# Routing ranks taken from the running-sum product, and expert counts carried by a small transfer

## The chip, the cores and the metric

The kernel runs on one core of one Trainium2 chip. The metric is the device time of one execution in microseconds (us), lower is better. The engines are named as in the profile: PE (TensorE, matrix products; PEld is its loading of weights), DVE (VectorE), ACT (ScalarE), POOL (GpSimd), SP (SyncE, which here only issues transfers).

## The reference, cut to what matters

One layer of a streaming encoder is computed for 4096 prompt tokens and 128 sample tokens: a norm, one input projection, a Mamba-2 group beside a gated MLP group, an output projection, and then a mixture of experts. In 128-token tiles that is 33 tiles, and all arithmetic is float32. The change touches two small pieces of it.

```
a_dt = dtr * a.reshape(G, R)
a_cs = jnp.cumsum(a_dt, axis=-1)               # 8 heads, running sum over the tokens of a chunk
...
g_sel = jnp.argmax(g_logits, axis=-1)          # one of 4 groups
top_val, top_idx = lax.top_k(e_sel_logits, 2)  # two of the 8 experts in it
expert_idx = (g_sel[:, None] * EXPERTS_PER_GROUP + top_idx)
order = jnp.argsort(flat_e)                    # tokens sorted by expert, 32 experts
counts = jnp.bincount(flat_e, length=N_EXPERTS)
```

The kernel has no sort. A token's place in its expert's list is the number of earlier tokens that picked the expert, its rank. For a tile of 128 tokens with a 0/1 matrix of picks (128 tokens x 32 experts) the ranks are a triangular matrix times the picks, plus what the earlier tiles counted. The running sums of the Mamba part are a triangular matrix times `adt` (128 tokens x 8 heads).

## The kernel before

All engines run programs written out by hand, each in its own fixed order, and meet only at semaphores (`wait_ge`, `then_inc`). Phase 1 goes over turns i = 0 to 33 (`over_tiles`). Turn i finishes tile i (state products, output projection, residual) and starts tile i+1 (input projection); in it tile i-1 is routed. So turn i picks the experts of tile i-1. Turn 31 (`to_sample`) is followed by the sample turn 32 and the end turn 33, and then comes phase 2, in which blocks of 128 listed tokens go through the experts; the first blocks of three experts (`EARLY`) are gathered already at the end of turn 31 from the lists as they are then.

PE in turn i: the projections `va`, the products of tile i (`pe_ydiag`, `pe_states`), `vb`, the channels `xa`, the rank products (`pe_rank`), the channels `xb`, in even turns `pe_mix_pair`, then `u`, the running sums (`pe_front_sums`), `z`, `pe_front_channels` and the output projection in three parts (`pe_out`). `pe_rank` makes two products with 32 columns: strict triangle times picks (ranks inside the tile) and ones times picks (the tile's counts on all partitions).

DVE in turn i: `dve_h2`, gate and state of tile i, `dve_route` (experts of tile i-1, ends with the picks `oh[:, 2, :]`), norms, then `dve_slots` (weights and list places of tile i-1), `dve_turn_rows`, `dve_mixed`, `dve_conv` and `dve_front` for tile i+1. `dve_slots` adds the tile's ranks to `carry` [128 x 32], adds the counts to `carry`, and hands the places to POOL, whose `pool_scatter` writes 2 x 128 entries into the list in DRAM. `carry` starts at the first place of each expert's list.

`dve_front` copies the running sums out of PSUM (L847), and SP's `sp_sums` stores them to DRAM and loads them back on all partitions (`dec<-running_sums`). Meanwhile DVE turns rows (L935 to L939) and then waits for that load at L860.

At the end of turn 31 SP waits for the lists of the first 31 tiles (`scattered`), loads the early entries (L1360), and behind that in SP's order stand the sample states (L1366, 2 MB) and the first expert's weights (L1302, L1305). DVE copies the early entries (L1010) and POOL gathers the rows (`pool_early_rows`, L1626), which PE turns (`pe_rows`, L1743).

Of the kernel before, what the change touches and what calls it, by code (L numbers as in the profile page):

```python
# [69 lines left out]
C_CNT = C_IE + NE  # L70
C_TOK = C_CNT + NE
C_HALF = C_TOK + 1
NSMALL = C_HALF + 2
C_TRI, C_STRI, C_TRI_S, C_ONES = (NSMALL + k * P for k in range(4))
# [48 lines left out]
def build(nc, x_rows, x_cols, consts_in, cols_in, bcast_in, w_in, w_out, w_out_T_in, ws_in, ws_smp_in, cache_in, st_old_in,  # L123
          st_T_in, slot_in, w_exp, final_g, y_out, conv_prompt, ssm_prompt, conv_sample, ssm_sample, gmlp_v_sample):
    ctx = ExitStack()
    with ctx:
# [36 lines left out]
        ident, tri, stri, tri_s = (cst[:, c:c + P] for c in (C_IDENT, C_TRI, C_STRI, C_TRI_S))  # L163
        ones = cst[:, C_ONES:NCONST]
        row_s, iota_g, iota_e = cst[:, C_ROW:C_IG], cst[:, C_IG:C_IE], cst[:, C_IE:C_CNT]
        to_count = cst[:, C_CNT:C_TOK]
# [47 lines left out]
        adt = sb("adt", [P, H])  # L214
        dtw = sb("dtw", [P, 8, H])
        e_in = sb("e_in", [P, 3 * H])
# [11 lines left out]
        oh = sb("oh", [P, 3, NE])  # L228
        rk = sb("rk", [P, NE])
        carry = sb("carry", [P, NE])  # L230
        slots = sb("slots", [P, 6], I32)
# [55 lines left out]
        sums_stored, sums_spread = sem("sums_stored"), sem("sums_spread")  # L287
        x2_stored, h2_stored = sem("x2_stored"), sem("h2_stored")
# [174 lines left out]
        def pe_turn(pe, tn):  # L463
            i, u = tn.i, tn.u
            v = 1 - u
            if tn.end:
                pe_end(pe)
                return
            if tn.sample:
                for b in range(2):  # L470
                    pe_rows(pe, b)
                pe.wait_ge(s["gx_out"], 2)
                pe_turned(pe, i)
                for b in range(2):
                    pe_out(pe, i, b, (s["x2_part"], 3 * i - 2 + b))
                pe_rank(pe, i, True, NT)
# [36 lines left out]
            pe_out(pe, i, 1, (s["z_out"], i + 2))  # L513
            pe_out(pe, i, 2, (s["gated_ready"], i + 1))
# [10 lines left out]
        def pe_rank(pe, i, after_decay, cb_read):  # L525

            pe.wait_ge(s["pick_ready"], i)
            pe.wait_ge(s["cb_read"], cb_read)
            if after_decay:
                pe.wait_ge(s["smp_dec_out"], 1)  # L530
            nc.tensor.matmul(rk_p, stri, oh[:, 2, :], start=True, stop=True)
            nc.tensor.matmul(cnt_p, ones[:, 0:1].broadcast_to([P, P]), oh[:, 2, :], start=True, stop=True).then_inc(s["rank_done"], 1)
# [25 lines left out]
        def pe_end(pe):  # L558
            pe.wait_ge(s["smp_masks"], 4)
            pe.wait_ge(s["gated_ready"], NT)  # L560
            pe_sample_update(pe, 0, 2)
            pe.wait_ge(s["x2_part"], 3 * NP + 2)
            pe_gate_up(pe, 0, (SLOT_AT[0], 32), 0, KD)
            pe_rank(pe, NT, False, NT)
            pe_rows(pe, 2)
            pe_gate_up(pe, 1, (SLOT_AT[1], 64), 0, KD)
# [392 lines left out]
        def dve_turn(dve, st, tn):  # L959
# [124 lines left out]
        def dve_route(dve, st, i):  # L1084
# [18 lines left out]
            V.tensor_tensor(oh[:, 2, :], oh[:, 0, :], oh[:, 1, :], ALU.add).then_inc(s["pick_ready"], 1)  # L1103

        def dve_slots(dve, st, i):
# [16 lines left out]
            st.link(V.tensor_tensor(oh[:, 0:2, :], oh[:, 0:2, :], rk[:, :].rearrange("p (a e) -> p a e", a=1).broadcast_to([P, 2, NE]), ALU.mult))  # L1122
            st.link(V.tensor_reduce(rt[:, 0:2], oh[:, 0:2, :], AX.X, ALU.add))
            st.inc(V.tensor_copy(slots[:, 0:2], rt[:, 0:2]))
# [31 lines left out]
        def dve_phase1(dve):  # L1156
# [6 lines left out]
            st.inc(V.tensor_scalar(carry[:, :], to_count, -1.0, float(P - 1), ALU.mult, ALU.add))  # L1163
# [47 lines left out]
        def pool_turn(pool, st, tn):  # L1211
# [108 lines left out]
        def sp_turn(sp, tn):  # L1320
# [189 lines left out]
        def dve_tables(dve, st):  # L1510


            nb, some, pend, pstart, nth = (eqt[:, :], em[:, :], oh[:, 0, :], oh[:, 1, :], oh[:, 2, :])
# [3 lines left out]
            dve.wait_ge(s["rank_read"], NT)  # L1517
            st.link(V.tensor_tensor(ni, carry[:, :], to_count, ALU.add))
# [7 lines left out]
            cmp = rk[:, :]  # L1526
# [255 lines left out]
        def pe_table_rows(pe):  # L1782

            pe.wait_ge(s["tab_cols"], 1)
            pe.wait_ge(s["rank_read"], NT)
# [265 lines left out]
```

## Time and profile before

| what | value |
|---|---|
| runs | 2737.02 us median of 3 (2734.02 to 2743.93) |
| the profiled execution's own time | 2734.35 us |
| its span from first to last instruction | 2732.5 us |
| mean granted clock of PE | 0.996 of full |
| PE busy | 2691.0 us, 98% of the span |
| DVE, ACT, POOL busy | 2123.4, 1415.0, 703.6 us |
| transfers | 360.59 MB, 132 GB/s on average |

Busy time is the union of an engine's instructions. A float32 product stands in the trace as two records with the same shape, each with a weight load of its own, so `x64` is 32 products. A record's duration is partly modelled and overlaps the next one's; the distance from one start to the next is the safe reading.

### The profile page before, as it was taken

How to read it: one execution, taken by the hardware profiler on the slowest of the kernel's cores; microseconds unless marked ns; L12 is line 12 of the kernel's file. 1: busy time of each engine (PE TensorE's matmuls, PEld its weight loads, DVE VectorE, ACT ScalarE, POOL GpSimd, SP SyncE). 2: the span in 40 equal slices, each digit the busy share in tenths (PEclk: the TensorE clock that was granted, in tenths of full speed). 3: DMA queues.
4: the chain of work that ended last, by engine and by line, in shares of the span. 5: the costliest groups of instructions: out<-in, count | busy, mean ns of one | idle time of the engine just before them, and what ended most of it. 6: DMA issues, size and time to landing. Idle time of an engine off the chain costs nothing.

```text
span 2732.5 us, 38705 instructions
## 1 busy us (share of the span) xinstructions
PE 2691.0 (98%) x11487; PEld 1741.9 (64%) x11487; DVE 2123.4 (78%) x6313; ACT 1415.0 (52%) x3262; POOL 703.6 (26%) x1278
## 2 busy tenths in 40 slices
PE   8999999999999999999999999999999999999996
PEld 6777677767776777777776777675444444444442
DVE  5777777677777767767767777776899999999997
ACT  2455544454445445554445444543666666666664
POOL 1021111211121112111211112112344444444444
PEclk9999999999999999999999999999999999999998
DMA  8212111121112111211122111237887777767654
GB/s 326 95 63 75 65 47 47 64 77 47 47 47 79 61 47 47 78 63 47 47 70 71 47 47 47 77 124 270 339 298 254 260 257 271 271 247 277 241 201 141
DMA packets 97589, 360.59 MB, mean 132 GB/s; under 512 B 29873, under 2 KB 31538, under 8 KB 87378
## 3 DMA queue, kind: packets, MB, share of 16 engines
q1 hardware_dynamic: 48850, 236.13, 24.5%
q0 software_dynamic: 48528, 121.90, 12.2%
q8 instruction: 100, 1.64, 0.2%
q14 instruction: 111, 0.91, 0.1%
HBM read 284.20 MB, written 121.46 MB: 148 GB/s over the span
## 4 chain that ended last, share of the span: by engine, by line
PE 95%; DMA 2%; DVE 2%; issue 1%; SPq 0%; POOL 0%; ACT 0%; POOLq 0%; DVEq 0%
PE PB L372 25%; PE PB L1761 20%; PE PB L383 17%; PE PB L460 12%; PE SS L1778 5%; PE TB L1778 5%; PE YB L460 4%; PE YB L414 2%; PE SS L423 1%; DMA arena<-in_w_in 1%; PE SS L427 1%; PE TB L436 1%; PE MB L405 1%; DVE xc L835 0%; DMA xc<-h_rows,bc 0%
## 5 line engine op out<-in xcount | busy, mean ns | idle before, releaser
L372 PE MATMUL PB<-arena,hT 128*128 128x512 f32 (+2 forms) x2112 | 726.6, 498 | 2.7 <-DVE x_res L955 1.5
L372 PEld LDWEIGHTS PB<-arena,hT 128*128 128x128 f32 x2112 | 396.6, 191 | 271.0 <-issue 222.9
L1761 PE MATMUL PB<-arena,hT 128*128 (+1 forms) x1280 | 562.5, 592 | 0.0
L383 PE MATMUL PB<-hT,arena 128*128 128x128 f32 x4224 | 486.5, 276 | 4.6 <-DVE arena L1171 4.6
L383 PEld LDWEIGHTS PB<-hT,arena 128*128 128x128 f32 x4224 | 481.1, 192 | 8.5 <-issue 4.8
L1761 PEld LDWEIGHTS PB<-arena,hT 128*128 128x128 f32 x1280 | 243.0, 190 | 304.8 <-issue 304.7
L460 PE MATMUL PB<-arena,tT 128*128 128x274 f32 (+1 forms) x1056 | 358.0, 493 | 0.3 <-ACT tT L646 0.3
L1208 POOL TENSOR_SCALAR rs<-sq 128x2 f32<-128x2 f32 (+1 forms) x66 | 12.6, 191 | 1207.0 <-ACT h L762 887.3
L1490 DVE STREAM_TRANSPOSE xdt<-gv 32x64 f32<-32x64 f32 x1232 | 290.5, 236 | 18.5
L460 PEld LDWEIGHTS PB<-arena,tT 128*128 128x128 f32 x1056 | 195.4, 190 | 139.9 <-issue 120.6
L835 DVE SCALAR_TENSOR_TENSOR xc<-xT,cols,xc 128x128 f32<-128x128 f32 x792 | 216.8, 347 | 3.5
L1856 ACT ACTIVATE h<-x_res 128x1024 f32<-128x1024 f32 x76 | 80.3, 1057 | 256.7 <-DVE x_res L1497 256.7
L762 ACT ACTIVATE h<-x_res 128x1024 f32<-128x1024 f32 x33 | 34.9, 1056 | 302.5 <-DVE x_res L955 302.5
L1631 POOL DMA_INDIRECT out_y<-arena,bc x76 | 82.5, 1086 | 330.2 <-DVE arena L1883 321.7
L1778 PE MATMUL SS<-arena,xdt 128*128 (+1 forms) x320 | 144.1, 593 | 2.2 <-DVE xdt L1490 1.6
L638 ACT ACTIVATE yb<-ycat 32x128 f32<-32x128 f32 x384 | 118.1, 308 | 53.7 <-DVE ycat L946 49.6
L1778 PE MATMUL TB<-arena,xdt 128*128 (+1 forms) x320 | 143.9, 592 | 0.6 <-ACT xdt L1852 0.6
L598 ACT ACTIVATE xT<-PB 128x512 f32<-128x512 f32 x64 | 38.3, 598 | 196.9 <-PE PB L383 196.1
L638 ACT ACTIVATE zz<-ycat 32x128 f32<-32x128 f32 x384 | 117.8, 307 | 35.1 <-DVE ycat L924 31.0
L1839 ACT ACTIVATE zz<-x_in 32x256 f32<-32x256 f32 x318 | 131.2, 412 | 8.3 <-DVE hT L1471 4.4
L460 PE MATMUL YB<-arena,tT 128*128 128x274 f32 x528 | 127.5, 394 | 0.0
L833 DVE TENSOR_SCALAR xc<-xT,cols 128x128 f32<-128x128 f32 x264 | 70.8, 342 | 64.8 <-issue 64.8
(294 smaller groups left out, 3897.6 us busy)
## 6 DMA issues: line engine op xcount, KB each, us to landing
arena<-in_w_expert SPq DMA_DIRECT2D x32, 2048.0 KB, 8.3
arena<-in_w_expert SPq DMA_DIRECT2D x32, 1024.0 KB, 5.6
h_rows<-h SPq DMA_DIRECT2D x34, 512.0 KB, 6.0
x_in<-in_x_rows SPq DMA_DIRECT2D x33, 512.0 KB, 4.4
hT<-in_x_cols SPq DMA_DIRECT2D x33, 512.0 KB, 3.5
x_res<-in_x_rows SPq DMA_DIRECT2D x33, 512.0 KB, 3.5
dec<-running_sums SPq DMA_DIRECT2D x33, 512.0 KB, 3.6
x_rows<-x_res SPq DMA_DIRECT2D x33, 512.0 KB, 5.3
```

Source lines behind the costliest of these rows:

```text
L372: mm = nc.tensor.matmul(out, hT[u][:, k, :], w_group(name)[:, k, :], start=k == 0, stop=k == KD - 1)
L383: mm = nc.tensor.matmul(PB[b][:, c * P:(c + 1) * P], w_block(name, c)[:, k, :], hT[u][:, k, :], start=k == 0, stop=k == KD - 1)
L460: mm = nc.tensor.matmul(out_p[b], tT[:, k, :], w_out_sb[b][:, k, :], start=k == 0, stop=k == KD - 1)
L638: ins = nc.scalar.activation(rows_moved[b][32 * q:32 * (q + 1), g * P:(g + 1) * P], rows_quarter(b, g, q), ACT.Copy)
L833: ins = V.tensor_scalar(dst, src, tap[:, w, c:c + 1], cols[:, R_CBIAS + c:R_CBIAS + c + 1], ALU.mult, ALU.add)
L835: ins = V.scalar_tensor_tensor(out=dst, in0=src, scalar=tap[:, w, c:c + 1], in1=dst, op0=ALU.mult, op1=ALU.add)
L1490: ins = V.transpose(hTb[u][32 * q:32 * (q + 1), :, 32 * g:32 * (g + 1)], by_block[32 * g:32 * (g + 1), :, q, :])
L1631: nc.gpsimd.indirect_dma_start(out=dram, in_=src, in_offset=None, bounds_check=last, oob_is_err=False, out_offset=bass.IndirectOffsetOnAxi ...
L1761: mm = nc.tensor.matmul(PB[u][:, :], hT[u][:, k, :], arena[:, bass.ds(slot + k * 2 * DE, 2 * DE)], start=k == 0, stop=k == KD - 1)
L1778: mm = nc.tensor.matmul(dn_bank[b % 2][n], hTb[b % 2][:, k, :], arena[:, bass.ds(slot + KD * 2 * DE + k * D + n * 512, 512)], start=k == 0 ...
L1839: ins = nc.scalar.activation(moved[g][32 * q:32 * (q + 1), :], quarter(b, g, q), ACT.Copy)
L1856: nc.scalar.activation(out, y_buf[u], ACT.Square, accum_out=sq[:, u:u + 1]).then_inc(s["fin_sq"], 1)
```

## The change

The strict triangle and the table of list starts leave the constants. Picks and `adt` now lie side by side in one tile, `picks_adt` [128 x 40], and the running sums and ranks side by side in PSUM.

From tile 2 to tile 31 one product of the full triangle with all 40 columns gives the running sums of tile t and the ranks of the picks made in turn t-1. The full triangle counts a token itself, and the place is corrected by a constant. In turn 31 (tile 32 has another triangle for its sums) the ranks get a product of their own behind the sums. `pe_rank` stays only for the last two tiles.

Nothing is carried on 128 partitions any more until then: the last row of the ranks, which holds all counts so far, is moved by a transfer of 128 bytes to `ahead` on partition 0 (SP, behind the two transfers of the sums), and the next `dve_route` adds it to the first row of the picks. `dve_slots` moves from behind the norms into `dve_front`, behind the turning of rows, and POOL's `pool_scatter` moves behind `pool_x_root`.

```
-        adt = sb("adt", [P, H])
+        picks_adt = sb("picks_adt", [P, NE + H])
+        picks, adt = picks_adt[:, 0:NE], picks_adt[:, NE:]
-        e_in = sb("e_in", [P, 3 * H])
+        rk_e_in = sb("rk_e_in", [P, NE + 3 * H])
+        rk, e_in = rk_e_in[:, 0:NE], rk_e_in[:, NE:]
...
         def pe_front_sums(pe, t):
             pe.wait_ge(s["dt_ready"], t + 1)
-            after(pe, s["rank_read"], t - 1)
-            nc.tensor.matmul(acs_p, tri_s if t == NP else tri, adt[:], start=True, stop=True).then_inc(s["sums_done"], 1)
+            after(pe, s["pick_ready"], t - 1)
+            if t < 2:
+                mm = nc.tensor.matmul(acs_p, tri, adt, start=True, stop=True)
+            elif t < NP:
+                mm = nc.tensor.matmul(sums_p, tri, picks_adt[:, :], start=True, stop=True)
+            else:
+                nc.tensor.matmul(acs_p, tri_s, adt, start=True, stop=True)
+                mm = nc.tensor.matmul(rk_p, tri, picks, start=True, stop=True)
+            mm.then_inc(s["sums_done"], 1)
...
-            if tn.prev:
-                pe_rank(pe, i, False, i + 1)
             project_channels(pe, v, 1, "xb", "proj_xb", [("gv_out", i + 2)])
...
         def dve_front(dve, st, t):
             dve.wait_ge(s["sums_done"], t + 1)
-            V.tensor_copy(e_in[:, 0:H], acs_p).then_inc(s["acs_out"], 1)
+            if t > 1:
+                V.tensor_copy(rk_e_in[:, 0:NE + H], sums_p).then_inc(s["acs_out"], 1)
+            else:
+                V.tensor_copy(e_in[:, 0:H], acs_p).then_inc(s["acs_out"], 1)
             if t > 0:
                 dve.wait_ge(s["ycat_hi"], t)
                 dve_turn_rows(dve, t - 1, 1)
+            if t > 1:
+                dve_slots(dve, st, t - 1)
...
         def dve_turn(dve, st, tn):
             if tn.prev:
                 dve_v(dve, st, i + 1)
-                dve_slots(dve, st, i)
-            if i == CLOSED:
-                for e in range(EARLY):
-                    V.tensor_scalar(carry[:, e:e + 1], carry[:, e:e + 1], float(T * e + P), None, ALU.max)
...
         def dve_route(dve, st, i):
-            V.tensor_tensor(oh[:, 2, :], oh[:, 0, :], oh[:, 1, :], ALU.add).then_inc(s["pick_ready"], 1)
+            if i == 1 or i == NT:
+                V.tensor_tensor(picks, oh[:, 0, :], oh[:, 1, :], ALU.add).then_inc(s["pick_ready"], 1)
+                return
+            st.inc(V.tensor_tensor(picks, oh[:, 0, :], oh[:, 1, :], ALU.add))
+            dve.wait_ge(count_moved, 16 * (i - 1))
+            if i == CLOSED + 1:
+                st.inc(V.tensor_scalar(ahead[:, 0:EARLY], ahead[:, 0:EARLY], float(P), None, ALU.max))
+            st.wait()
+            V.tensor_tensor(picks[0:1, :], picks[0:1, :], ahead[:, :], ALU.add).then_inc(s["pick_ready"], 1)
...
         def dve_slots(dve, st, i):
-            dve.wait_ge(s["rank_done"], i)
-            st.link(V.tensor_tensor(rk[:, :], rk_p, carry[:, :], ALU.add))
-            V.tensor_tensor(carry[:, :], carry[:, :], cnt_p, ALU.add).then_inc(s["rank_read"], 1)
+            if i < NP:
+                dve.wait_ge(s["acs_out"], i + 2)
...
             st.link(V.tensor_reduce(rt[:, 0:2], oh[:, 0:2, :], AX.X, ALU.add))
-            st.inc(V.tensor_copy(slots[:, 0:2], rt[:, 0:2]))
+            st.link(V.scalar_tensor_tensor(out=rt[:, 0:2], in0=rt[:, 3:6:2], scalar=float(T), in1=rt[:, 0:2], op0=ALU.mult, op1=ALU.add))
+            st.inc(V.tensor_scalar(slots[:, 0:2], rt[:, 0:2], float(T * NE - 1), None, ALU.add))
...
         def pool_turn(pool, st, tn):
-            if tn.prev:
-                pool_scatter(pool, i)
             if tn.next2:
                 pool.wait_ge(s["xsq_ready"], i + 3)
                 pool_x_root(pool, st, i + 2)
+            if tn.prev:
+                pool_scatter(pool, i)
...
         def sp_turn(sp, tn):
             if tn.next:
                 sp_sums(sp, i + 1)
+            if tn.next and tn.prev:
+                sp.dma_start(ahead[:, :], rk[P - 1:P, :]).then_inc(count_moved, 16)
             if tn.to_sample:
                 sp.wait_ge(scattered, 32 * CLOSED)
```

On PE, in turn 2 (an even turn) of the kernel before, from the channels to the running sums (the names are output tile <- inputs and then the output's shape; line numbers are those of each kernel):

```order
L383 MATMUL PB<-hT,arena 128x128 x32
L531 MATMUL MB<-oh,cst 128x32
L532 MATMUL MB<-oh,cst 128x32
L383 MATMUL PB<-hT,arena 128x128 x32
L436 MATMUL TB<-gv,wsT 128x128 x8
L372 MATMUL PB<-arena,hT 128x512 x8
L398 MATMUL MB<-adt,cst 128x8
L372 MATMUL PB<-arena,hT 128x512 x8
```

The same stretch of the changed kernel:

```order
L384 MATMUL PB<-hT,arena 128x128 x64
L444 MATMUL TB<-gv,wsT 128x128 x8
L373 MATMUL PB<-arena,hT 128x512 x8
L402 MATMUL MB<-picks_adt,cst 128x40
L373 MATMUL PB<-arena,hT 128x512 x8
```

The two rank products are gone and the product between `u` and `z` has 40 columns in place of 8.

On DVE, in the same turn, the changed kernel's `dve_front` from the copy of the sums to its first use of the sums that SP has spread (before, none of the rows from L1127 to L1152 stood there):

```order
L855 COPY rk_e_in<-MB 128x40
L947 STREAM_TRANSPOSE tT<-ycat 32x4x32 x4
L949 STREAM_TRANSPOSE tT<-zz 128x2x4x32
L951 STREAM_TRANSPOSE tT<-zz 128x4x32
...
L1134 TENSOR_TENSOR slots<-slots,gexo 128x1
L1148 TENSOR_TENSOR oh<-oh,rk_e_in 128x64
L1149 TENSOR_REDUCE rt<-oh 128x2
L1150 SCALAR_TENSOR_TENSOR rt<-rt 128x2
L1151 TENSOR_SCALAR slots<-rt 128x2
L1152 TENSOR_SCALAR tok_id<-tok_id 128x1
L872 COPY rk_e_in<-dec 128x8
```

Twelve small instructions of `dve_slots` now stand between the turned rows and the use of the spread sums. Thirteen stood behind the norms before.

On SP, around the end of turn 31 of the changed kernel:

```order
DMA running_sums<-rk_e_in 128x8
DMA dec<-running_sums 128x1024
DMA ahead<-rk_e_in 1x16x2
DMA early<-slot_tokens 128x3x2
DMA out_ssm_prompt<-state 128x512
DMA out_v_sample<-gv 128x512
DMA arena<-in_state 128x4096
DMA arena<-in_w_expert 128x4096
```

Only the row with `ahead` is new; but the wait ahead of the `early` row is for the scatter of turn 31, which now comes out of `dve_front`.

## Rows read from the trace of the kernel before

**Rows 1.** The page: busy time of each engine.

```profile
PE 2691.0 (98%) x11487; PEld 1741.9 (64%) x11487; DVE 2123.4 (78%) x6313; ACT 1415.0 (52%) x3262; POOL 703.6 (26%) x1278
```

**Rows 2.** Windows: length, then busy of each engine, clock, DMA share, GB/s.

```profile
200.00:1000.00 800.00, 800.00 (x4084) 589.18 (x4084) 579.66 (x1794) 395.21 (x900) 135.59 (x349) 1.00 0.18 59
```

**Rows 3.** Timeline, PE, odd turn: channels with ranks, `u`, sums (start, length).

```profile
803.09 7.31 PE L383 MATMUL PB<-hT,arena 128*128 128x128 f32 x64
810.23 0.31 PE L531 MATMUL MB<-oh,cst 128*128 128x32 f32 x2
...
810.60 7.39 PE L383 MATMUL PB<-hT,arena 128*128 128x128 f32 x64
817.82 7.03 PE L372 MATMUL PB<-arena,hT 128*128 128x512 f32 x16
824.69 0.28 PE L398 MATMUL MB<-adt,cst 128*128 128x8 f32 x2
```

**Rows 4.** Timeline, PE, turn 0: channels without ranks, then 64-column products.

```profile
76.16 7.31 PE L383 MATMUL PB<-hT,arena 128*128 128x128 f32 x64
83.30 1.90 PE L414 MATMUL YB<-xdt,x_in 128*128 128x64 f32 x16
85.03 1.08 PE L423 MATMUL SS<-state,xc 128*128 128x256 f32 x4
```

**Rows 5.** Timeline, PEld, even turn: weight loads at the rank products.

```profile
864.65 0.30 PEld L531 LDWEIGHTS MB<-oh,cst 128*128 128x128 f32 x2
...
865.10 1.08 PEld L383 LDWEIGHTS PB<-hT,arena 128*128 128x128 f32 x9
```

**Rows 6.** Timeline of SP and DVE: spread of the sums, next turn's picks.

```profile
829.22 0.32 SPq L1318 DMA_DIRECT2D dec<-running_sums  x1
...
860.53 0.19 DVE L1103 TENSOR_TENSOR oh<-oh 128x32 f32<-128x32 f32 x1
```

**Rows 7.** Timeline, DVE: first of the 13 slot instructions, and what follows them.

```profile
864.41 0.21 DVE L1111 TENSOR_SCALAR slots<-rt 128x1 f32<-128x1 f32 x1
...
866.71 1.26 DVE L935 STREAM_TRANSPOSE tT<-ycat 32x128 f32<-32x128 f32 x4
```

**Rows 8.** Waits of DVE, 200 to 1800 us: total, times, longest.

```profile
DVE e_in L860 <- DMA dec<-running_sums: 95.3, 29, 4.5
```

**Rows 9.** Timeline, even turn: DVE's shortest wait, residual additions, PE's next projection.

```profile
446.71 0.17 DVE L860 COPY e_in<-dec 128x8 f32<-128x8 f32 x1 [2.90 <-DMA dec<-running_sums]
...
457.36 1.03 DVE L955 TENSOR_TENSOR x_res<-x_res,PB 128x512 f32<-128x512 f32 x2
...
459.55 1.72 PE L372 MATMUL PB<-arena,hT 128*128 128x264 f32 x7
```

**Rows 10.** Timeline of DVE and SP at the end of turn 31.

```profile
1827.56 0.32 DVE L1132 COPY arena<-xc 128x128 f32<-128x128 f32 x2
...
1831.43 0.26 DVE L857 TENSOR_TENSOR cbm<-dec,cst 128x64 f32<-128x64 f32 x1 [2.08 <-DMA dec<-running_sums]
...
1841.30 0.17 DVE L1010 CAST bc<-early 128x3 int32<-128x3 f32 x1
...
1828.99 0.50 SPq L1366 DMA_DIRECT2D arena<-in_state  x1
...
1840.79 0.34 SPq L1302 DMA_DIRECT2D arena<-in_w_expert  x1
```

**Rows 11.** Transfers, 1820 to 1880 us: issues, KB, median us to landing.

```profile
arena<-in_state SPq DMA_DIRECT2D x1, 2048.0 KB, 8.7
...
slot_tokens<-slots POOLq DMA_INDIRECT x2, 3.9
...
early<-slot_tokens SPq DMA_DIRECT2D x1, 3.0 KB, 4.2
```

**Rows 12.** Timeline of POOL and PE: the early gather and who waits.

```profile
1842.36 2.36 POOL L1626 DMA_INDIRECT xc<-h_rows,bc  x1 [27.30 <-DVE bc L1011]
...
1853.07 1.09 PE L1743 MATMUL TB<-cst,xc 128*128 128x128 f32 x8 [0.25 <-DMA xc<-h_rows,bc]
```

More of the change, by code:

```diff
@@ L69 @@
 C_IE = C_IG + NG
-C_CNT = C_IE + NE
-C_TOK = C_CNT + NE
+C_TOK = C_IE + NE
 C_HALF = C_TOK + 1
 NSMALL = C_HALF + 2
-C_TRI, C_STRI, C_TRI_S, C_ONES = (NSMALL + k * P for k in range(4))
+C_TRI, C_TRI_S, C_ONES = (NSMALL + k * P for k in range(3))
 NCONST = C_ONES + NE
@@ L162, in build @@
         cst = sb("cst", [P, NCONST])
-        ident, tri, stri, tri_s = (cst[:, c:c + P] for c in (C_IDENT, C_TRI, C_STRI, C_TRI_S))
+        ident, tri, tri_s = (cst[:, c:c + P] for c in (C_IDENT, C_TRI, C_TRI_S))
         ones = cst[:, C_ONES:NCONST]
-        row_s, iota_g, iota_e = cst[:, C_ROW:C_IG], cst[:, C_IG:C_IE], cst[:, C_IE:C_CNT]
-        to_count = cst[:, C_CNT:C_TOK]
+        row_s, iota_g, iota_e = cst[:, C_ROW:C_IG], cst[:, C_IG:C_IE], cst[:, C_IE:C_TOK]
         tok0, neg_half = cst[:, C_TOK:C_HALF], cst[:, C_HALF:NSMALL]
@@ L227, in build @@
         em = sb("em", [P, NE])
-        oh = sb("oh", [P, 3, NE])
-        rk = sb("rk", [P, NE])
+        oh = sb("oh", [P, 2, NE])
         carry = sb("carry", [P, NE])
+        ahead = sb("ahead", [1, NE])
         slots = sb("slots", [P, 6], I32)
@@ L523, in pe_router_weights, with pe_rank @@
             mm.then_inc(s["wow_full"], 1)
-        def pe_rank(pe, i, after_decay, cb_read):
+        def pe_rank(pe, i, after_decay):
             pe.wait_ge(s["pick_ready"], i)
-            pe.wait_ge(s["cb_read"], cb_read)
+            after(pe, s["rank_read"], i - NP)
+            pe.wait_ge(s["cb_read"], NT)
             if after_decay:
                 pe.wait_ge(s["smp_dec_out"], 1)
-            nc.tensor.matmul(rk_p, stri, oh[:, 2, :], start=True, stop=True)
-            nc.tensor.matmul(cnt_p, ones[:, 0:1].broadcast_to([P, P]), oh[:, 2, :], start=True, stop=True).then_inc(s["rank_done"], 1)
+            nc.tensor.matmul(rk_p, tri, picks, start=True, stop=True)
+            nc.tensor.matmul(cnt_p, ones[:, 0:1].broadcast_to([P, P]), picks, start=True, stop=True).then_inc(s["rank_done"], 1)
         def pe_sample_states(pe):
@@ L563, in pe_end @@
             pe_gate_up(pe, 0, (SLOT_AT[0], 32), 0, KD)
-            pe_rank(pe, NT, False, NT)
+            pe_rank(pe, NT, False)
             pe_rows(pe, 2)
@@ L1118, in dve_slots @@
             st.inc(V.tensor_tensor(w2, w1, gexo[:, NG:], ALU.mult))
-            dve.wait_ge(s["rank_done"], i)
-            st.link(V.tensor_tensor(rk[:, :], rk_p, carry[:, :], ALU.add))
-            V.tensor_tensor(carry[:, :], carry[:, :], cnt_p, ALU.add).then_inc(s["rank_read"], 1)
-            st.link(V.tensor_tensor(oh[:, 0:2, :], oh[:, 0:2, :], rk[:, :].rearrange("p (a e) -> p a e", a=1).broadcast_to([P, 2, NE]), ALU.mult))
+            if i < NP:
+                dve.wait_ge(s["acs_out"], i + 2)
+            elif i == NP:
+                dve.wait_ge(s["rank_done"], 1)
+                st.inc(V.tensor_copy(rk, rk_p))
+                V.tensor_copy(carry[:, :], cnt_p).then_inc(s["rank_read"], 1)
+                st.wait()
+            else:
+                dve.wait_ge(s["rank_done"], 2)
+                dve.wait_ge(s["rank_read"], 1)
+                st.inc(V.tensor_tensor(rk, rk_p, carry[:, :], ALU.add))
+                V.tensor_tensor(carry[:, :], carry[:, :], cnt_p, ALU.add).then_inc(s["rank_read"], 1)
+                st.wait()
+            st.link(V.tensor_tensor(oh[:, 0:2, :], oh[:, 0:2, :], rk.rearrange("p (a e) -> p a e", a=1).broadcast_to([P, 2, NE]), ALU.mult))
             st.link(V.tensor_reduce(rt[:, 0:2], oh[:, 0:2, :], AX.X, ALU.add))
-            st.inc(V.tensor_copy(slots[:, 0:2], rt[:, 0:2]))
+            st.link(V.scalar_tensor_tensor(out=rt[:, 0:2], in0=rt[:, 3:6:2], scalar=float(T), in1=rt[:, 0:2], op0=ALU.mult, op1=ALU.add))
+            st.inc(V.tensor_scalar(slots[:, 0:2], rt[:, 0:2], float(T * NE - 1), None, ALU.add))
             V.tensor_scalar(tok_id[:, :], tok_id[:, :], float(P), None, ALU.add).then_inc(s["slots_ready"], 1)
@@ L1510, in dve_tables @@
         def dve_tables(dve, st):
-            nb, some, pend, pstart, nth = (eqt[:, :], em[:, :], oh[:, 0, :], oh[:, 1, :], oh[:, 2, :])
+            nb, some, pend, pstart, nth = (eqt[:, :], em[:, :], oh[:, 0, :], oh[:, 1, :], picks)
             ni = slots32[:, 0:NE]
@@ L1516, in dve_tables @@
             block, ebase, kth, start, place, last = col[0:6]
-            dve.wait_ge(s["rank_read"], NT)
-            st.link(V.tensor_tensor(ni, carry[:, :], to_count, ALU.add))
+            dve.wait_ge(s["rank_read"], 2)
+            st.link(V.tensor_scalar(ni, carry[:, :], float(P - 1), None, ALU.add))
             st.link(V.tensor_scalar(ni, ni, 7, None, ALU.logical_shift_right))
@@ L1784, in pe_table_rows @@
             pe.wait_ge(s["tab_cols"], 1)
-            pe.wait_ge(s["rank_read"], NT)
+            pe.wait_ge(s["rank_read"], 2)
             for c in range(4):
@@ L1988 @@
     upper = lane[:, None] <= lane[None, :]
-    for c, mask in ((C_IDENT, lane[:, None] == lane[None, :]), (C_TRI, upper), (C_STRI, lane[:, None] < lane[None, :]),
-                    (C_TRI_S, upper & same)):
+    for c, mask in ((C_IDENT, lane[:, None] == lane[None, :]), (C_TRI, upper), (C_TRI_S, upper & same)):
         consts[:, c:c + P] = mask
```

13 lines of the change are left out of this document (6 added, 7 removed).

## The prediction

> **What bounds the kernel now.** I read the busy times of the page first: PE is busy 98% of the span [rows 1]. Since such a share is an average, the windows come next: from 200 to 1000 us PE is busy all 800 us at a granted clock of 1.00 [rows 2]. No PE wait stands in that stretch at all, while DVE is busy 579.66 us of it and the DMA engines 0.18. So in the turns of phase 1 whatever leaves PE's stream leaves the time, and nothing else does, as long as no wait takes its place. The third view is the timeline of PE around the products that go, and the fourth the timelines of DVE, SP and POOL at the places to which work moves.
>
> **PE: what two rank products cost.** Going by starts, the first rank record begins at 810.23 and the channels go on at 810.60 [rows 3]: 0.37 us. That reading is too low, because the 64 records behind it then take 7.22 us (810.60 to 817.82) where the 64 ahead of it took 7.14. The whole stretch is the better measure: 803.09 to 817.82 is 14.73 us with ranks, and 64 channel records alone take 7.14 us in turn 0 as well (76.16 to 83.30) [rows 4], so two such groups are 14.28 us. The ranks cost 14.73 - 14.28 = 0.45 us, which is 4 records at 0.1116 us, the pace of the channel records (7.14/64). The weight loads say why: from the first rank load at 864.65 to the next channel load at 865.10 there are 0.45 us for 4 loads [rows 5]. A record with few columns lasts as long as its weight load.
>
> 31 turns (1 to 31) lose the two products: 31 x 0.45 = 13.8 us, with the low reading 31 x 0.37 = 11.5 us. The rank products of the last two tiles stay.
>
> The rule behind it is in the Trainium skill, "TensorE: Matmul & The Clock Gate", section "LDWEIGHTS": a load takes the number of weight columns over 1.2 GHz, 107 ns for 128, whatever the product's width. The trace agrees with 0.1116 us. The same page speaks against the change, too: its table in "Back-to-back issue gap" gives an isolated product of up to 64 columns some 60 cycles, 25 ns, and by that the four records would be worth 0.1 us a turn and the change 3 us. The rows above decide for the load.
>
> **PE: what the wider product costs.** Forty columns in place of eight. Sixteen records of 64 columns take 1.73 us (83.30 to 85.03) [rows 4], 0.108 each, no more than a weight load. So widths up to 64 are hidden under the load, and I take 0. The other bound is a price by column: 512-column records take 6.87/16 = 0.429 us [rows 3], so (0.429 - 0.1116)/384 = 0.83 ns a column, times 32 columns, two records and 30 turns is 1.6 us. In turn 31 the ranks stay a product by themselves: two records more, 0.22 us.
>
> Sum for PE: -13.8 + 0.2 = -13.6 us, with bounds -11.5 + 0.2 + 1.6 = -9.7 and -13.8.
>
> **The new wait of PE.** The sums product now waits for the picks. They are ready at 860.53 [rows 6]; the rank product, which wants them now, loads at 864.65 [rows 5], and the sums product comes 14.5 us behind it (810.23 to 824.69) [rows 3], near 879. Some 18 us are to spare in place of 4, so 0.
>
> **The count's transfer.** It is issued behind the spread of the sums, at about 829.6, and DVE wants it at the picks of the next turn, at 860.5 [rows 6]. That is 31 us for 128 bytes. No transfer of a few KB in the rows took over 4.2 us [rows 11]; 0. Queued behind it on SP are loads with slack in microseconds for an issue of 0.3. In `dve_route` it adds one instruction on one partition and a link between two, 0.2 to 0.4 us of DVE; the next thing that needs DVE there (norms, `v`) is used by PE more than 6 us later. Its cover is PE's channels.
>
> **DVE: slots moved into the front.** The 13 instructions take 864.41 to 866.71, 2.30 us, 0.18 each [rows 7]. Twelve of them move: 2.1 us. They fill the wait at L860 for the spread sums, 95.3 us in 29 turns, 3.3 us on average [rows 8]. The shortest that I found is 2.90 us [rows 9], so 0.8 us of it are left. If the cover were gone, the excess would run through the decay and the row work to the residual addition. Its two halves start at 457.36 and the first is done near 458.0, and PE asks for it at 459.55 [rows 9]: another 1.5 us of slack. Only slots of more than 2.90 + 1.5 = 4.4 us stop PE, and twice 2.1 does not. I take 0. The copy of 40 columns from PSUM in place of 8 costs a few hundredths, inside the same slack. POOL's scatter goes with the slots to where POOL otherwise waits. DVE's earlier place gets 2.3 us freer, where it waits for PE's channels anyway: no gain.
>
> **The end of turn 31.** Here the move has a chain behind it. Before, the scatter of turn 31 was long done when SP came to the early entries at 1827.5. Now slots start at 1827.56 and end at 1829.7. The masks behind them took 1.8 us (1827.56 to 1831.43 - 2.08, the wait) and end at 1831.5, where the spread sums are there at 1831.43 [rows 10]: DVE is late by 0.1 us. POOL scatters from about 1830.0, the second of the pair is issued at 1831.4 and lands 2.3 to 3.9 us later, at 1833.7 to 1835.3; the early entries take 4.2 [rows 11] and are there at 1838.0 to 1839.6. DVE asks for them at 1841.30 [rows 10]. 1.7 to 3.3 us are left, so this wait too is covered, by DVE's own front.
>
> Queued behind SP's wait are the stores and the sample states, 2 MB, issued at 1828.99 with 8.7 us to landing; they now end near 1843.3 in place of 1837.7, beside the first expert's load that starts at 1840.79 and the gather that POOL issues at 1842.36. PE waited for that gather already, 0.25 us at 1853.07 [rows 12]. The gather shared the DMA engines with expert weights before and shares them with states and weights now, so its own part should stay; but this is the one place where PE has no slack. I take 0.3 us (the DVE shift and a little contention), with bounds 0 and 2 us. The extra rank product of turn 31 (0.22 us) stands ahead of that wait and may be absorbed by it.
>
> In the last two tiles `dve_route` and `dve_slots` get one to three instructions more, 0.2 to 0.5 us at 0.18 each [rows 7]. I take 0, bound 0.5.
>
> **Sum.** -13.6 + 0.3 = -13.3 us. The profiled execution took 2734.35 us for a span of 2732.5, so it would be 2721.0, with a span of 2719.2. It lies 2.7 us under the median of the runs shown, 2737.02; the median goes to 2723.7, 0.49% less. With the bounds the gain is 13.8 at most and 9.7 - 2.5 = 7.2 us at least. Half a per cent, 13.7 us, is about what a measurement of this kernel can tell from no change, and the forecast lies on that line.
>
> **The rivals.**
> - Columns are the price, not weight loads. If PE charged a rank record by its columns, four records of 32 would be 4 x 32 x 0.83 ns = 0.11 us a turn, 3.3 us in all, less up to 1.6 for the wider product: about 2735. That is the page's table above turned into a rule of this kernel. Against it stand the 14.73 us. Chance 0.03.
> - The end of turn 31 takes some of it back. If the early entries come late (scatter in 3.9 and a landing of 8.7, as the states had in the same stretch, would be 1844), DVE, the gather and PE are some 3 us late; if the gather gets less of the DMA engines, up to 2 us on top. Gain 8 to 11 us, 2726 to 2729. For it speaks the 0.25 us wait without slack, against it the 1.7 to 3.3 us ahead of DVE. Chance 0.12.
> - DVE's front becomes the bound. This one ends slower. It needs slots that take over 4.4 us in an even turn, or a spread of the sums that comes as late as the longest wait, 4.5 us, with the slots not inside it. At one microsecond past that point 15 even turns lose 15 us, the gain is gone, and at two the kernel takes about 2754. All rows that I have put slots at 2.1 to 2.3 us. Chance 0.05.
> - More than counted comes back (shorter waits in the first turns and at the phase change, where PE stood idle): gain over 15 us, below 2722. Chance 0.05.
>
> The forecast has the rest, 0.75.
>
> **How the numbers follow.** Forecast 2723.7. Medians of three runs of this kernel scatter by 2 or 3 us (2734.02 to 2743.93 for single ones), so the forecast's own range is 2720 to 2728. The range 2716 to 2732 also takes in the second rival, the fourth and the low bound of the sum. Around the line of 0.5% the forecast splits almost evenly, a little to the near side, as every bound that I could not fix lowers the gain: 0.33 faster, 0.42 the same. With the rivals: faster 0.33 + 0.05 = 0.38; same 0.42 + 0.03 + 0.12 = 0.57; slower 0.05.
>
> **What would show each step.** In the changed kernel's timeline the two channel groups of a turn should read as 128 records in 14.28 us, and the product with 40 columns should cost what the one with 8 cost. DVE's wait at the spread sums should shrink from 3.3 to about 1.2 us on average and stay above zero, and PE should have no wait from 200 to 1800 us. The early entries should land before DVE asks, and PE's wait for the first gather should stay under 1 us. Wrong would be: a distance of 0.37 us or less gained per turn, a PE wait for DVE's residual rows in even turns, or a wait of several microseconds at the early gather.

## The result, and the profile after

The changed kernel takes 2723.14 us, the median of 6 runs (2722.03 to 2725.3). The kernel before took 2737.32 us (6 runs, 2734.02 to 2743.93). The ratio is 0.9948 with a 95% interval of 0.9937 to 0.9959, so the gain is 0.52%, 14.2 us, and the half per cent lies inside the interval. The forecast was 2723.7 us.

The page of the changed kernel, span and busy times (against [rows 1]), then the costliest group of PE (busy us, mean ns, idle before it and its releaser):

```profile
span 2723.5 us, 38491 instructions
PE 2679.5 (98%) x11365; PEld 1732.0 (64%) x11365; DVE 2126.4 (78%) x6312; ACT 1414.8 (52%) x3262; POOL 704.0 (26%) x1278
...
L373 PE MATMUL PB<-arena,hT 128*128 128x512 f32 (+2 forms) x2112 | 728.7, 499 | 5.3 <-DVE x_res L967 3.1
```

PE lost 122 of its records: 31 x 4 for the rank products, less 2 for the ranks of turn 31. PE's share is 98% as before, so the share does not tell what the saved work was worth; the timeline does. An odd turn (13) on PE's timeline (start, length, count), against [rows 3], and the first projection of the two turns behind it:

```profile
801.82 14.46 PE L384 MATMUL PB<-hT,arena 128*128 128x128 f32 x128
816.11 7.03 PE L373 MATMUL PB<-arena,hT 128*128 128x512 f32 x16
822.98 0.31 PE L402 MATMUL MB<-picks_adt,cst 128*128 128x40 f32 x2
823.12 7.11 PE L373 MATMUL PB<-arena,hT 128*128 128x512 f32 x16
...
844.90 3.72 PE L373 MATMUL PB<-arena,hT 128*128 128x264 f32 x16
...
900.77 3.72 PE L373 MATMUL PB<-arena,hT 128*128 128x264 f32 x16
```

The channels now take 816.11 - 801.82 = 14.29 us where they took 14.73: 0.44 us less. The product with 40 columns takes 0.14 us from its start to the next start, as the one with 8 columns did.

PE's waits in the changed kernel, and the wait of DVE at the spread sums from 200 to 1780 us (us in all, times, longest), against [rows 8]:

```profile
PE TB L393 <- POOL rs L1272: 6.7, 1, 6.7
PE PB L384 <- DVE arena L1197: 4.9, 1, 4.9
PE PB L373 <- DVE x_res L967: 3.1, 2, 2.5
...
PE TB L1771 <- DMA dec<-h_rows,bc: 1.2, 1, 1.2
...
DVE rk_e_in L872 <- DMA dec<-running_sums: 43.9, 29, 3.6
```

DVE's wait is 43.9/29 = 1.5 us on average in place of 3.3. The slots stand where the rest of it was. PE's wait for the residual rows (`x_res`) stands twice, and the timeline shows where:

```profile
129.33 5.49 PE L373 MATMUL PB<-arena,hT 128*128 128x264 f32 x16 [2.52 <-DVE x_res L967]
...
1231.41 3.80 PE L373 MATMUL PB<-arena,hT 128*128 128x264 f32 x16 [0.61 <-DVE x_res L967]
```

The same place in the kernel before:

```profile
126.93 3.80 PE L372 MATMUL PB<-arena,hT 128*128 128x264 f32 x16 [1.49 <-DVE x_res L955]
```

The wait at 129.33 is the start of the second turn. There PE lost 2.52 us by waiting, and 16 records that take 3.72 us elsewhere took 5.49 us. The windows (length, busy of PE, PEld, DVE, ACT, POOL, then the granted clock, DMA share, GB/s) show the clock there:

```profile
126.80:129.30 2.50, 0.01 (x1) 0.00 (x0) 2.50 (x4) 0.00 (x0) 0.00 (x0) 1.00 0.00 0
129.30:131.00 1.70, 1.67 (x4) 1.38 (x5) 0.66 (x3) 1.12 (x2) 0.00 (x0) 0.55 0.00 0
131.00:133.00 2.00, 2.00 (x6) 1.46 (x6) 0.96 (x1) 0.03 (x1) 0.74 (x2) 0.53 0.00 0
133.00:136.00 3.00, 3.00 (x22) 2.74 (x21) 0.33 (x1) 1.08 (x1) 0.00 (x0) 1.00 0.00 0
```

After the idle stretch the granted clock was 0.55 and 0.53, close to 0.5, the lower level of 1.2 GHz, and it was 1.00 again from 133. In the kernel before the same wait was 1.49 us, and the 16 records behind it took 3.80 us.

For the end of turn 31, rows of SP, DVE, POOL and PE from the timeline, against [rows 10] and [rows 12]:

```profile
1824.64 0.37 SPq L1388 DMA_DIRECT2D early<-slot_tokens  x1
...
1832.42 0.16 DVE L1018 CAST bc<-early 128x3 int32<-128x3 f32 x1
...
1822.46 1.01 POOL L1305 DMA_INDIRECT slot_tokens<-slots  x1 [0.30 <-issue]
1833.48 1.23 POOL L1654 DMA_INDIRECT xc<-h_rows,bc  x1 [10.01 <-DVE bc L1019]
...
1843.93 1.03 PE L1771 MATMUL TB<-cst,xc 128*128 128x128 f32 x8
1846.17 1.06 PE L1771 MATMUL TB<-cst,dec 128*128 128x128 f32 x8 [1.21 <-DMA dec<-h_rows,bc]
```

The scatter landed 2.2 us after its issue and the early entries 1.9 us after theirs, at 1826.5. DVE asked for them at 1832.42, without a wait. PE does not wait for the first gather any more. It waits 1.21 us for the second, by this profile for the gather; at the same place before it waited 1.21 us for ACT, and a second profile of the changed kernel puts the same 1.21 us down to ACT as well, so the gather is hardly the cause.

### The profile page after: what moved, and what is told of

Read it like the earlier page. It is cut to its first block, busy times and chain, and to the rows that moved or that the text cites. A ratio compares the mean times of both kernels' runs of the same rounds, so it can differ in the third digit from the quotient of the medians.

```text
span 2723.5 us, 38491 instructions
## 1 busy us (share of the span) xinstructions
PE 2679.5 (98%) x11365; PEld 1732.0 (64%) x11365; DVE 2126.4 (78%) x6312; ACT 1414.8 (52%) x3262; POOL 704.0 (26%) x1278
## 4 chain that ended last, share of the span: by engine, by line
PE 93%; DVE 3%; DMA 2%; issue 1%; POOL 0%; SPq 0%; ACT 0%; POOLq 0%; DVEq 0%
PE PB L373 24%; PE PB L1789 20%; PE PB L384 17%; PE PB L468 12%; PE SS L1806 5%; PE TB L1806 5%; PE YB L468 4%; PE YB L422 2%; DMA arena<-in_w_in 1%; PE SS L431 1%; PE SS L435 1%; PE TB L444 1%; DVE xc L842 1%; PE MB L413 0%; DMA dec<-h_rows,bc 0%
## 5 line engine op out<-in xcount | busy, mean ns | idle before, releaser
L384 PE MATMUL PB<-hT,arena 128*128 128x128 f32 x4224 | 479.6, 276 | 4.9 <-DVE arena L1197 4.9
L1305 POOL DMA_INDIRECT slot_tokens<-slots x66 | 69.1, 1047 | 419.0 <-DVE tok_id L1152 408.9
```

The lines of the kernel that those rows point to most:

```text
L384: mm = nc.tensor.matmul(PB[b][:, c * P:(c + 1) * P], w_block(name, c)[:, k, :], hT[u][:, k, :], start=k == 0, stop=k == KD - 1)
```

## The experiments

All are edits of the changed kernel. Three theories are told apart. Theory 1: a narrow product costs PE its weight loads, 0.1116 us for each of two records, so the gain is what leaves PE's stream. Theory 2: the gain comes from work moved on DVE and POOL. Theory 3: a product costs by its columns.

| run | us, median | ratio to the kernel before, 95% | channels of an odd turn, us |
|---|---|---|---|
| changed, first | 2724.24 | 0.9956 (0.9939 to 0.9973) | 14.29 |
| two products of 32 | 2736.79 | 1.0002 (0.9992 to 1.0011) | 14.74 |
| two of 8 | 2736.43 | 1.0002 (0.9992 to 1.0012) | 14.74 |
| two of 64 | 2737.16 | 1.0003 (0.9994 to 1.0013) | 14.74 |
| one of 32 | 2729.03 | 0.9973 (0.9963 to 0.9983) | 14.52 |
| ranks apart | 2729.17 | 0.9974 (0.9965 to 0.9983) | 14.29 |
| 12 more on DVE | 2727.70 | 0.9966 (0.9953 to 0.9980) | 14.29 |
| 24 more on DVE | 2794.98 | 1.0208 (1.0193 to 1.0224) | 14.29 |
| scatter back | 2722.37 | 0.9943 (0.9928 to 0.9958) | 14.29 |
| sums first | 2721.29 | 0.9939 (0.9926 to 0.9953) | 14.29 |
| changed, again | 2723.89 | 0.9952 (0.9938 to 0.9965) | 14.29 |
| sums first, again | 2722.63 | 0.9945 (0.9932 to 0.9959) | 14.29 |

The runs were made in several groups, each with the kernel before beside it, so runs of different groups are best compared by their ratios. The column on the channels is the distance from their first start to the start of the product behind them; for the run with 24 more instructions it is 827.14 to 841.43.

**The changed kernel as it is.** No edit.

> The changed kernel as it is, as the base of this group and as a second profile of its start. Both theories: 0.995 of the kernel before. If the wait of 2.5 us for the residual rows in the first turn and the low granted clock behind it belong to the change, they stand here again at the same size; if they come from how the first transfers fall, they are of another size.

2724.24 us. The wait in front of the second turn was 1.75 us and the records behind it took 3.80 us, with a granted clock of 1.00. So the 2.52 us and the low clock behind it are the first profile's; a wait at this place is in all three profiles of the changed kernel (2.52, 1.75, 1.82) and was there before at 1.49. What makes its size differ stays open.

**Products put back between the channels.** The products work on constants, write unused PSUM, and their results are not used. The edit, with (2, 32), (2, 8), (1, 32) and (2, 64) for n and w:

```
+            if tn.prev:
+                for _ in range(n):
+                    nc.tensor.matmul(MB[:, 432:432 + w], tri, tri[:, 0:w], start=True, stop=True)
             project_channels(pe, v, 1, "xb", "proj_xb", [("gv_out", i + 2)])
```

> The changed kernel with two products of 32 columns put back between the channels of turns 1 to 31; they read constants, write unused PSUM and wait for nothing. Theory 1 (a narrow record costs a weight load, 0.1116 us): 4 records x 31 = 13.8 us slower than the changed kernel, so the same as the kernel before (ratio 1.000). Theory 2 (the gain came from the moved slots and scatter or from waits): under 5 us slower, ratio 0.996.

> As the run with two products of 32 columns, but with 8 columns each. Theory 1 (weight load): the same 13.8 us, ratio 1.000. Theory 3 (price by column, 0.83 ns each, from the 512-column rows): 4 x 8 x 0.83 ns x 31 = 0.8 us, ratio 0.995.

> One product of 32 columns in place of two, as if only the counts were still made by a product and the ranks came with the sums. Theory 1: half, 6.9 us slower than the changed kernel, ratio 0.9975. So 6.9 us of the gain would belong to the transfer of the counts and 6.9 us to the shared product. Theory 2: under 3 us.

> As the run with two products of 32 columns, but with 64 columns each. Theory 1: the same 13.8 us, ratio 1.000 to 1.001. Theory 3 (price by column): 4 x 64 x 0.83 ns x 31 = 6.6 us for the 64 columns and half of it for the 32, so this run would be 3.3 us above that one.

PE's timeline of an odd turn, two of 32:

```profile
804.89 7.31 PE L384 MATMUL PB<-hT,arena 128*128 128x128 f32 x64
812.04 0.53 PE L504 MATMUL MB<-cst 128*128 128x32 f32 x4
812.40 7.39 PE L384 MATMUL PB<-hT,arena 128*128 128x128 f32 x64
819.63 7.03 PE L373 MATMUL PB<-arena,hT 128*128 128x512 f32 x16
```

Two of 8:

```profile
804.54 7.31 PE L384 MATMUL PB<-hT,arena 128*128 128x128 f32 x64
811.69 0.51 PE L504 MATMUL MB<-cst 128*128 128x8 f32 x4
812.05 7.39 PE L384 MATMUL PB<-hT,arena 128*128 128x128 f32 x64
819.28 7.03 PE L373 MATMUL PB<-arena,hT 128*128 128x512 f32 x16
```

Two of 64:

```profile
804.12 7.31 PE L384 MATMUL PB<-hT,arena 128*128 128x128 f32 x64
811.26 0.56 PE L504 MATMUL MB<-cst 128*128 128x64 f32 x4
811.66 7.36 PE L384 MATMUL PB<-hT,arena 128*128 128x128 f32 x64
818.86 7.03 PE L373 MATMUL PB<-arena,hT 128*128 128x512 f32 x16
```

All three stretches are 14.74 us long, with 8, 32 and 64 columns. Theory 3 falls. The time of the kernel before comes back (ratio 1.0002, 1.0002 and 1.0003) although slots, scatter and counts stay where the change put them, and so theory 2 falls as well. One product costs half in the timeline, 802.22 to 816.74 = 14.52 us, 0.23 us a turn or 6.5 to 7 us in all. The medians say 4.8 us against the run beside it and 7.8 us against two products. Single executions of the run scatter from 2727.89 to 2733.61, so the timeline is the better measure of a half.

**The shared product taken apart.**

```
             elif t < NP:
-                mm = nc.tensor.matmul(sums_p, tri, picks_adt[:, :], start=True, stop=True)
+                nc.tensor.matmul(acs_p, tri, adt, start=True, stop=True)
+                mm = nc.tensor.matmul(rk_p, tri, picks, start=True, stop=True)
```

> The changed kernel with the shared product of 40 columns taken apart in tiles 2 to 31: one of 8 columns for the sums and one of 32 for the ranks, in the same place, with the same wait. Theory 1 (a weight load for each record): 2 records x 30 turns x 0.1116 = 6.7 us slower than the changed kernel, ratio 0.9975 to the kernel before. Theory 3 (price by column): the same as the changed kernel, since the columns are the same.

The same columns in two products (an odd turn on PE's timeline):

```profile
823.82 0.28 PE L402 MATMUL MB<-picks_adt,cst 128*128 128x8 f32 x2
823.96 0.39 PE L403 MATMUL MB<-picks_adt,cst 128*128 128x32 f32 x2
824.18 6.26 PE L373 MATMUL PB<-arena,hT 128*128 128x512 f32 x14
```

The gap to the next projection is 0.36 us in place of 0.14, 0.22 a turn, and 30 turns make 6.6 us. The whole stretch agrees: from the start of `u` to the start of the product behind `z` it is 14.18 us (816.95 to 831.13) in place of 13.96 (816.11 to 830.07 in the changed kernel). The median is 5.3 us above the changed kernel in the same group (2729.17 against 2723.89). So the gain has two halves of about 0.22 us a turn: the ranks that ride along with the sums, and the counts that are moved by a transfer.

**Slots made longer.** The added instructions write a spare column, their results are not used:

```
                 dve_slots(dve, st, t - 1)
+                for _ in range(12):              # 24 in the second run
+                    st.link(V.tensor_scalar(spare[:, 8:9], tok0, 1.0, None, ALU.add))
```

> The changed kernel with 12 more one-column instructions on DVE, each linked to the next, behind the slots in the front (0.18 us each by the slot rows, so about 2.2 us). By the cover counted (1.3 us of wait left at the spread sums, then 1.5 us until PE asks for the residual rows in even turns, about 2.8 us) PE does not wait: 0 to 2 us slower than the changed kernel. Rival (DVE's front already sets PE's pace): 15 to 30 turns x 2.2 us = 33 to 66 us slower.

> 24 such instructions, about 4.3 us. The cover of even turns, 2.8 us, is passed by 1.5 us, that of odd turns (1.6 + 2.7 us) is about reached: 15 x 1.5 = 22 us slower than the changed kernel, between 15 and 35 us, with waits of PE for the residual rows in even turns. If the cover is larger than counted: under 5 us. Rival as before: 65 us or more.

Twelve took 2.22 us and cost 4.6 us (2727.70 against 2723.14 of the first result; by the ratios, 0.9966 and 0.9948, 4.9 us), more than the 0 to 2 expected. DVE's timeline in an even turn of that run:

```profile
886.37 2.22 DVE L864 TENSOR_SCALAR spare<-cst 128x1 f32<-128x1 f32 x12
888.63 0.35 DVE L874 COPY rk_e_in<-dec 128x8 f32<-128x8 f32 x1
...
899.44 1.04 DVE L969 TENSOR_TENSOR x_res<-x_res,PB 128x512 f32<-128x512 f32 x2
```

And PE's:

```profile
892.63 3.87 PE L468 MATMUL PB<-arena,tT 128*128 128x274 f32 x16
896.33 3.86 PE L468 MATMUL YB<-arena,tT 128*128 128x274 f32 x16
900.27 3.80 PE L373 MATMUL PB<-arena,hT 128*128 128x264 f32 x16
```

In the changed kernel the residual additions of that turn begin here:

```profile
898.98 1.03 DVE L967 TENSOR_TENSOR x_res<-x_res,PB 128x512 f32<-128x512 f32 x2
```

The wait at the spread sums is gone. PE goes on at 900.27, 3.94 us after 896.33, where two such groups lie 3.70 apart (892.63 to 896.33). That is 0.24 us in an even turn, and the 16 records then take 3.64 us to the next start where they take 3.56 without such a stop. 15 x 0.32 = 4.8 us, the loss. PE went on 0.83 us after the residual additions began (899.44). In the changed kernel they begin at 898.98 and PE goes on at 900.77, so the slack there is 1.79 - 0.83 = 0.96 us and not 1.5. What fits beside the slots is then some 2.22 - 0.24 = 2.0 us of DVE's work, not 2.8.

Twenty-four took 4.48 us and cost 72 us, far over the 15 to 35 expected. PE's timeline, the end of an even turn, of an odd one and of the next even one:

```profile
808.36 3.86 PE L468 MATMUL YB<-arena,tT 128*128 128x274 f32 x16
814.37 5.49 PE L373 MATMUL PB<-arena,hT 128*128 128x264 f32 x16 [2.15 <-DVE x_res L969]
...
871.31 3.80 PE L373 MATMUL PB<-arena,hT 128*128 128x264 f32 x16 [0.94 <-DVE x_res L969]
...
929.57 3.80 PE L373 MATMUL PB<-arena,hT 128*128 128x264 f32 x16 [2.15 <-DVE x_res L969]
```

And windows behind the two waits of 2.15 us (granted clock 0.66 and 1.00):

```profile
814.40:818.00 3.60, 3.60 (x11) 2.90 (x12) 1.48 (x4) 1.15 (x2) 0.76 (x2) 0.66 0.00 0
929.60:933.20 3.60, 3.60 (x16) 3.09 (x17) 1.48 (x4) 1.15 (x2) 0.76 (x2) 1.00 0.00 0
```

Here is what the expectation missed. It had even turns pass their cover by 1.5 us and odd ones just reach it; even turns wait 2.15 us and odd ones 0.94. And the clock comes on top in some turns: in 8 of the 15 even turns it falls behind the wait and the 16 records take 5.49 us, in the other 7 they take 3.80 us at a clock of 1.00, behind a wait of the same length (2.08 to 2.18 us). By starts, against 3.70 us from the last group to the new turn and 3.56 us for the 16 records, an even turn loses 2.39 us with the clock up (6.01 and 3.64) and 4.07 with the clock down (6.01 and 5.32), an odd turn 1.19 (4.81 and 3.64). 7 x 2.39 + 8 x 4.07 + 15 x 1.19 = 67 us. Another 5.8 us are lost at the end of turn 31, where PE waits 0.23 and 1.92 us and its clock is low for some 8 us. That is 73 us, against 72 measured. So past its cover a microsecond on DVE costs PE about a microsecond in the turn, and some 1.7 us more in those turns in which the clock falls. What decides in which of them it falls stays open.

**POOL's scatter back in its old place.**

```
+            if tn.prev:
+                pool_scatter(pool, i)
             if tn.next2:
                 pool.wait_ge(s["xsq_ready"], i + 3)
                 pool_x_root(pool, st, i + 2)
-            if tn.prev:
-                pool_scatter(pool, i)
```

> The changed kernel with POOL's scatter ahead of the root of the next tile again, as in the kernel before. POOL then waits for slots that now end some 5 us into the output projection, and the root that PE's spread product needs is late by their distance: slots at 889.3, scatter until 892.0, root until 893.2, spread product near 895.7 in an even turn. Theory: covered, the same as the changed kernel within 2 us, 2.5 us to spare. Rival: the move of the scatter is needed, and PE waits at the spread product in every turn, 10 us or more.

2722.37 us, a ratio of 0.9943 where the changed kernel has 0.9948 to 0.9956: the same within the intervals. PE waits for the root that the spread product needs once, for 6.7 us at the start of the kernel, as in the changed kernel, and never behind that. So the move of the scatter is worth nothing that these runs can tell; its old place is covered too.

**Sums first in the first turn.** In turn 0 DVE turned the lower rows of tile 0 ahead of copying the sums of tile 1; the edit swaps them.

```
         def dve_turn(dve, st, tn):
-            if tn.first:
-                dve_turn_rows(dve, i, 0)
             dve_front(dve, st, i + 1)
...
         def dve_front(dve, st, t):
+            if t == 1:
+                dve_turn_rows(dve, 0, 0)
             if t > 0:
                 dve.wait_ge(s["ycat_hi"], t)
```

> The changed kernel with one edit in the first turn: DVE copies the sums of tile 1 ahead of turning the lower rows of tile 0, not behind it, so that the spread of the sums starts 2.0 us earlier. Theory: PE's wait of 1.5 to 2.5 us in front of the second turn goes down by 2 us or to zero, and with it the stretch of low granted clock behind a longer wait: 1.5 to 3.7 us faster than the changed kernel, ratio about 0.994 of the kernel before. Rival: DVE's next steps wait for something else there: 0.

> The changed kernel once more, beside the version with the sums first on the same chip. 0.995 of the kernel before. In the profile PE's wait in front of the second turn between 1.5 and 2.6 us, and a low granted clock behind it only if it is over 2 us.

> The version with the sums copied first in the first turn, once more. If it is really better than the changed kernel: 1.5 to 2 us under the run beside it, ratio 0.994. If the first result was chance: the same as that run.

In both profiles the wait in front of the second turn is gone: PE starts it at 127.55 and 127.12 without one, where the changed kernel starts it at 128.62 to 129.33 in three profiles. (The first of the two has a wait of 0.71 us one turn later, at 182.51; the changed kernel's run at the head of this section had 0.46 us there, at 183.40.) The medians are 2721.29 and, beside the changed kernel, 2722.63 against 2723.89. That is 1.3 us less, but the runs of the two overlap (2720.39 to 2723.45 and 2722.24 to 2726.72). The wait is shown to be gone; that the time is better is likely but not shown, and by no more than some 1 to 2 us. Its 2721.29 us is the lowest median of all runs. The changed kernel beside it waited 1.82 us, inside the 1.5 to 2.6 expected, with a clock of 1.00 behind the wait.

## Why the prediction was right

- **PE is the bound, and what leaves its stream leaves the time.** Shown. Putting two idle products back restored the time of the kernel before, within 0.1%.
- **0.45 us a turn, not 0.37.** Shown by the stretches of 14.74, 14.52 and 14.29 us. The reading from the rank record to the next channel record (0.37 us) is short by 0.08 us, which the next group gives back. With it the products alone would have been put at 11.5 us.
- **The wider product is free.** Shown for 40 columns in the changed kernel, and for 8 to 64 in the products put back. Its bound of 1.6 us was not needed.
- **The weight load as the reason.** The price of a record does not move with its columns from 8 to 64 and equals the distance of the weight loads [rows 5]. The Trainium skill, "TensorE: Matmul & The Clock Gate", section "LDWEIGHTS (loading the stationary operand)", puts a load of 128 columns at 107 ns; the 0.1116 us of this trace agree within 5%. No run changed the number of weight columns, so the reason is supported and not shown by itself.
- **The new wait and the transfer of the counts.** Both were put at 0, and the profile has neither: PE's product with 40 columns (L402) never waits for the picks, and DVE, where it adds the moved counts (L1119), never waits for their transfer.
- **Slots in the front: 2.1 us, covered.** They took 2.11 us (1818.65 to 1820.76 in turn 31), and the wait left is 1.5 us on average against 1.2 forecast. The slack behind it was too large in the sum: 0.96 us measured, 1.5 counted, because the release comes 0.83 us after the first addition starts and not some 0.64 (457.36 to 458.0), and because the additions lie nearer to PE's next projection: 1.79 us in the changed kernel, where the same turn had 2.07 before and the turn that the prediction read had 2.19. The change itself stayed inside it. The bound of 4.4 us for the slots was too high by 0.3: at 2.11 + 2.22 = 4.33 us PE already loses time, so the bound is near 4.1. The third rival's price was too low: with slots of 2.11 + 4.48 = 6.59 us, 2.2 past its bound, it gives 15 x 2.2 = 33 us, and the run lost 72, as odd turns wait too and the clock falls in some even ones.
- **PE has no wait from 200 to 1800 us.** Wrong by one wait: 0.61 us at 1231.41. Six of the experiments' profiles have it at the same turn too, from 0.48 us (two of 32) to 1.83 us (sums first, again), but others do not, the first experiment with the changed kernel among them. It is the spread of the sums that is late in that turn. In the changed kernel it was issued 2.08 us behind the store, where most turns have 1.40, and DVE's copy came 4.84 us behind its issue, where most turns have 3.5 to 4.0; DVE waited 2.99 us for it behind the slots. Before, DVE waited 4.46 us for it in that turn; now it came 5.1 us behind the turned rows (2.11 of slots, 2.99 of wait). So PE's wait comes from the transfers and not from the slots. One more turn has a late store (3.49 us from 1486.63 to the spread), and it costs PE 0.2 us. Why the transfers are slow there stays open.
- **The end of turn 31.** The direction was right, the margin too small: scatter and early entries landed in 2.2 and 1.9 us in place of the 2.3 to 3.9 and 4.2 assumed, and 5.9 us were left in place of 1.7 to 3.3. The likely reason, not tried by itself, is what runs beside them. Before, the early entries were issued at 1827.51, 0.38 us behind the spread of the sums (512 KB), and the share of the DMA engines was 0.53 and 0.94 over the next 3 us; now they are issued 6.4 us behind that spread, at a share of 0.03, which rises to 0.43 over the next 1.5 us. The sample states follow them by 1.5 and 1.4 us in the two kernels, so they do not make the difference. The 0.3 us taken for the end of the turn were not lost, and the 0.25 us that PE waited for the first gather are gone. That the extra rank product of turn 31 is absorbed by the gather's wait was not tried by itself.
- **The profiled execution.** Forecast 2721.0, measured 2725.3. The longer wait at the start and its low clock account for 2.7 us, (2.52 - 1.49) + (5.49 - 3.80). PE came to that wait 1.4 us later already (its last group ahead of it starts at 122.95 against 121.58), and the wait at 1231.41 with the slower start behind it is 0.9 us. The other five runs lie at 2722.03 to 2723.21.
- **The median.** Forecast 2723.7, measured 2723.14. The term that carries it, 31 x 0.45 us, is right by its mechanism. That the rest comes out within 0.6 us is in part luck: the sum has no term for stretches of low clock, and they come and go between executions of this one kernel by 3 us and more (last section).

## What to carry to other kernels

On an engine that never idles, measure a small instruction by a whole stretch with and without it, never by the distance to its neighbour. A narrow product costs 0.22 us here whatever its columns, the time of its two weight loads, so columns that share the weights of a product already in the stream are free, up to 64 in these runs, and a product moved into a transfer or into another product is a gain even when its result is tiny. Before work is moved under a wait, count the wait and the slack behind it in the tightest turn: here 1.2 and about 1 us were left, 2.0 us in all by the run with 12 instructions, and with 24 PE waits in every turn and in some turns loses its clock on top.

## What was not expected of the hardware

PE's granted clock falls after short waits, but not after each. After 2.52 us of idle it was 0.55 and 0.53 until about 133 (some 3.7 us), and 16 records took 5.49 us in place of 3.72. In the run with 24 instructions on DVE, 8 of 15 waits of 2.08 to 2.18 us were followed by the same 5.49 us, with a clock of 0.56 to 0.68 over 3.6 us, and the other 7 by 3.80 us at 1.00. After waits of 1.83, 1.82, 1.75 and 1.49 us the same records took 3.80 us. So a fall costs some 1.7 us in these rows, and the length of the wait alone does not tell whether it comes.

It also comes with no wait at all. At the end of turn 31 the changed kernel's second profile (the first experiment) has these rows of PE, and then windows (columns as above) that show PE busy throughout:

```profile
1831.91 2.80 PE L422 MATMUL SS<-xdt,x_in 128*128 128x64 f32 x16
1834.50 6.46 PE L468 MATMUL PB<-arena,tT 128*128 128x274 f32 x16
```

```profile
1829.00:1831.50 2.50, 2.50 (x25) 2.32 (x21) 2.50 (x5) 0.48 (x2) 0.80 (x1) 1.00 0.93 311
1834.00:1837.00 3.00, 3.00 (x10) 2.40 (x10) 2.19 (x4) 0.00 (x0) 1.39 (x2) 0.50 0.98 407
```

The two groups take 8.88 us (1831.91 to the next start at 1840.79) where they take 5.55 in the first profile (1834.68 to 1840.23, clock 1.00), so this stretch costs 3.3 us. The profiles of the changed kernel run again, of one product of 32 and of two of 64 have it too; those of two of 32, two of 8, ranks apart, 12 more on DVE, scatter back and both with sums first do not, nor does the one profile of the kernel before. (Scatter back and the first run with sums first fall some 10 us later, behind waits of 1.21 and 1.11 us.) It comes and goes in the changed kernel itself; with one profile of the kernel before, nothing can be said of how often it comes there, and what brings it stays open. It is as large as the scatter of single runs of one kernel, and a quarter of the gain that is measured here.
